# Hybrid encoder layer on eight cores: another order of ScalarE, VectorE and TensorE work in the recurrence's output pass

### Which function is being tuned?

```python
def hgrn2_bidirectional(hq, hi, hog, hf_fwd, hf_bwd, lb_fwd, lb_bwd, norm_g):
    q = silu(hq); v = hi                      # 4 heads, K = V = 128, S = 2048
    f = lb + (1.0 - lb) * sigmoid(fpre)       # for each direction
    k = (1.0 - lb) * sigmoid(-fpre); g = log(f)
    o = hgrn2_scan(q, k_f, v, g_f) + flip(hgrn2_scan(flip(q), flip(k_b), flip(v), flip(g_b)))
    o = o * lax.rsqrt(jnp.mean(jnp.square(o), axis=-1, keepdims=True) + RMS_EPS)
    return o.reshape(B, S, HG_V) * norm_g * jax.nn.silu(hog)
# S_t = diag(f_t) S_{t-1} + k_t v_t^T ; o_t = S_t^T q_t, in chunks
```

### Which lines change?

On TensorE the fourth projection group of the output gate goes from behind the outputs of step 3 to behind those of step 4. On ScalarE the squares and the root of block 1 go from behind `hg_X(h + 1, 1, 1)` to ahead of the gate's four evictions. On VectorE, in the passes of heads 0 to 2, the third scan pair goes from before the first normalisation in step 3 to behind the key product of step 4, the fourth from step 4 to step 6, between the mask and `hg_y(h, 1)`, and the second normalisation from behind to ahead of the key product of step 5. The order of head 3 is as before.

```diff
--- before.py
+++ after.py
@@ -1027,8 +1027,8 @@
                     if h < 3 and m < 3:
                         hg_proj(HGO, h, m)
                     hg_O(h, m)
-                    if h < 3 and m == 3:
-                        hg_proj(HGO, h, m)
+                    if h < 3 and m == 4:
+                        hg_proj(HGO, h, 3)
                     if h == 3:
                         hg_proj("mq", 3, 2 * m)
                         hg_proj("mq", 3, 2 * m + 1)
@@ -1371,11 +1371,11 @@
                     hg_sq(h, 0)
                     hg_rms(h, 0)
                     hg_X(h + 1, 0, 0)
+                    hg_sq(h, 1)
+                    hg_rms(h, 1)
                     for n in range(4):
                         hg_evict(HGO, h, n)
                     hg_X(h + 1, 1, 1)
-                    hg_sq(h, 1)
-                    hg_rms(h, 1)
                     hg_E(h + 1, 0, 0)
                     hg_E(h + 1, 1, 1)
                     hg_X(h + 1, 1, 0)
@@ -1704,23 +1704,30 @@
                             hg_qt(h, s - (3 if h >= 1 else 5), j)
                 for m in range(8):
                     hg_mask(h, m)
-                    if more and m in (1, 2):
+                    if not more:
+                        if m == 3:
+                            hg_on(h, 0)
+                        if m == 5:
+                            hg_y(h, 0)
+                            hg_on(h, 1)
+                        if m == 6:
+                            hg_y(h, 1)
+                        continue
+                    if m in (1, 2):
                         hg_scan(h + 1, *HALVES[m - 1])
-                    if m == 3:
-                        if more:
-                            hg_scan(h + 1, 1, 0)
+                    elif m == 3:
                         hg_on(h, 0)
-                    if more and m == 4:
+                    elif m == 4:
                         hg_kt(h + 1, 0, 0)
+                        hg_scan(h + 1, 1, 0)
+                    elif m == 5:
+                        hg_y(h, 0)
+                        hg_on(h, 1)
+                        hg_kt(h + 1, 1, 1)
+                    elif m == 6:
                         hg_scan(h + 1, 0, 1)
-                    if m == 5:
-                        hg_y(h, 0)
-                        if more:
-                            hg_kt(h + 1, 1, 1)
-                        hg_on(h, 1)
-                    if m == 6:
                         hg_y(h, 1)
-                    if more and m == 7:
+                    elif m == 7:
                         hg_kt(h + 1, 1, 0)
                 hg_on(h, 2)
             hg_y(3, 2)
```

### Where does the old version spend its time?

The page is one execution under the profiler, slowest core; times in us unless marked ns, Lnnn a source line. Parts: engine busy times, 40 slices in busy tenths (PEclk is TensorE's granted clock), DMA queues, the critical chain, the costliest instruction groups (busy, mean ns, idle before and its releaser), DMA issues.

```text
span 1263.5 us, 17626 instructions; the slowest of 8 cores (1253.0 to 1263.5 us)
## 1 busy us (share of the span) xinstructions
PE 1167.9 (92%) x7032; PEld 580.7 (46%) x7032; DVE 773.4 (61%) x1205; ACT 534.2 (42%) x943; POOL 176.7 (14%) x193
## 2 busy tenths in 40 slices
PE   5799959879787989999999999999999999999997
PEld 3344437445544545444444444444444444444443
DVE  6876558576767325444444459975374756653688
ACT  2577677486866447222222227741303021123332
POOL 1000000203122110444444330010000000000000
PEclk9999979989997989999999999999999999999998
DMA  7823420011105237433333247062422331210122
GB/s 168 236 90 98 122 66 2 10 26 18 18 9 108 68 43 173 93 75 75 74 75 74 73 118 199 1 100 34 67 34 34 48 53 34 34 34 1 51 100 116
DMA packets 43509, 90.10 MB, mean 71 GB/s; under 512 B 2722, under 2 KB 25634, under 8 KB 41764
## 3 DMA queue, kind: packets, MB, share of 16 engines
q0 software_dynamic: 30768, 39.85, 20.3%
q1 hardware_dynamic: 12660, 49.14, 11.1%
HBM read 115.71 MB, written 13.11 MB: 102 GB/s over the span
## 4 chain that ended last, share of the span: by engine, by line
PE 78%; ACT 11%; DVE 6%; DMA 3%; issue 2%; POOL 0%; SPq 0%; DVEq 0%; ACTq 0%; POOLq 0%
PE pp L1138 18%; PE pp L1149 17%; PE pp L1099 13%; PE pp L1104 7%; PE pp L894 6%; ACT big L1159 6%; PE pp L794 4%; PE pp L1121 3%; PE pp L891 2%; DVE big L1486 2%; ACT big L1269 2%; PE pp L848 2%; PE pp L790 2%; DMA big<-w_nv 1%; PE pp L787 1%
## 5 line engine op out<-in xcount | busy, mean ns | idle before, releaser
L1159 ACT ACTIVATE big<-pp 128x512 f32<-128x512 f32 (+6 forms) x476 | 316.4, 686 | 612.2 <-PE pp L1138 264.9
L1486 DVE TENSOR_TENSOR big<-pp,big 128x512 f32<-128x512 f32 (+2 forms) x480 | 319.4, 672 | 320.5 <-PE pp L1104 136.9
L1138 PE MATMUL pp<-big 128*128 128x512 bf16 x1024 | 224.0, 379 | 0.3 <-ACT big L1159 0.3
L1149 PE MATMUL pp<-big 128*128 128x512 bf16 x1024 | 222.5, 379 | 0.0
L1099 PE MATMUL pp<-big 128*128 128x512 bf16 x768 | 183.1, 382 | 1.2 <-ACT big L1159 1.2
L1149 PEld LDWEIGHTS pp<-big 128*128 128x128 bf16 x1024 | 100.2, 98 | 120.8
L1138 PEld LDWEIGHTS pp<-big 128*128 128x128 bf16 x1024 | 99.6, 98 | 118.5 <-ACT big L1159 0.5
L1099 PEld LDWEIGHTS pp<-big 128*128 128x128 bf16 x768 | 75.4, 98 | 92.7 <-issue 3.0
L894 PE MATMUL pp<-big 128*128 128x512 bf16 x448 | 111.4, 400 | 6.4 <-ACT big L1159 6.4
L1104 PE MATMUL pp<-big 128*128 128x512 bf16 x384 | 98.6, 379 | 0.0
L1159 ACT ACTIVATE big<-big 128x8 f32<-128x8 f32 (+4 forms) x76 | 74.4, 1022 | 22.9 <-DVE big L1765 17.4
(11 more groups left out here) (124 smaller groups left out, 1117.2 us busy)
## 6 DMA issues: line engine op xcount, KB each, us to landing
big<-x SPq DMA_DIRECT2D x32, 512.0 KB, 6.3
big<-w_ff POOLq DMA_DIRECT2D x16, 1024.0 KB, 8.3
y<-big SPq DMA_DIRECT2D x25, 512.0 KB, 2.6
big<-nab SPq DMA_DIRECT2D x8, 1232.0 KB, 5.3
big<-w_mg POOLq DMA_DIRECT2D x8, 768.0 KB, 7.3
big<-y SPq DMA_DIRECT2D x9, 512.0 KB, 16.2
big<-w_hgs POOLq DMA_DIRECT2D x16, 256.0 KB, 3.8
big<-lnp SPq DMA_DIRECT2D x6, 512.0 KB, 7.9
```

Source lines behind the costliest of these rows:

```text
L1138: pe.go(e.matmul(out=bk, lhsT=w1[g % 2][:, kc, fb * 128:(fb + 1) * 128], rhs=x1T[:, kc, tb * 512:(tb + 1) * 512], start=(kc == 0), stop=(k ...
L1149: pe.go(e.matmul(out=bk, lhsT=hT[g_ % 3][:, fb, i * 128:(i + 1) * 128], rhs=w2[g_ % 3][:, fb, hf * 512:(hf + 1) * 512], start=(g_ == g and ...
L1159: act.go(e.activation(out=out, in_=in_, func=func, scale=scale), s)
L1486: dve.go(e.tensor_tensor(out=out, in0=in0, in1=in1, op=op), s)
```

### How long did it take before?

| | |
|---|---|
| time, median of 3 runs | 1266.87 us (1266.65 to 1268.62) |
| profiled execution: span of the slowest core, core 0 | 1263.5 us |
| spans of the eight cores | 1253.0 to 1263.5 us |
| busy, share of the span | PE 92%, DVE 61%, ACT 42%, POOL 14% |
| mean granted TensorE clock, core 0 | 0.973 |
| output passes of heads 0, 1, 2 | about 252 to 280, 309 to 336, 366 to 393 us |
| PE busy in 262 to 274 us, granted clock | 6.54 us of 12, 0.85 |
| PE busy in 382 to 394 us, granted clock | 8.58 us of 12, 0.64 |
| one `hg_X` / table load / mask / `hg_y` in these passes | 1.06 / 1.28 / 0.67 / 0.75 us |
| `hg_sq` and `hg_rms` of one block together (first pass, 270.45 to 272.05 us) | 1.60 us |

### Faster or slower?

Run time went up by 0.58%.

The changed kernel takes 1274.09 us (median of 4 runs, 1271.86 to 1275.53); the kernel before took 1267.25 us beside it. The ratio is 1.0058 (95% interval 1.0046 to 1.0070), so the change costs about 7.4 us, 5.8 to 8.9. The forecast had 1271.0 us, a loss of 3.75 against 1267.25, or 4.1 against the 1266.87 that it started from.

The account below looks back on a forecast made before the run. No engine alone bounds the three output passes, but the chain across TensorE, ScalarE and VectorE up to the next block's transposes. Losses of 1.9 + 0.5 + 2.0 = 4.4 us, a little off for slack, gave 1271.0 us, range 1266.3 to 1274.5.

Parts of the forecast that it names:

- The wait for the second normalisation goes: Second output transposes on TensorE no longer wait for the second normalisation: 7.4 us in three passes, up to 3.3 each.
- The fourth projection group of the output gate starts 1.7 us later and still runs at the lower clock: TensorE, first pass: the group starts near 266.0 us instead of 264.27 and probably still takes 3.3 us.
- The strongest way to the other side: Fourth gate group at full clock, 1.9 instead of 3.3 us: 1265 us; faster by over 0.2% was given 0.08.
- ScalarE gets the time of the root back, VectorE does not; the key transposes slip: First pass: ScalarE regains 1.6 us, VectorE does not; next block's first transposes start near 277.5 us instead of 274.70.
- The passes lose 1.9, 0.5 and 2.0 us, 4.4 in all: Three output passes preparing a next block: 1.9, 0.5 (value evictions hide most) and 2.0 us, sum 4.4 us slower.
- Something (0.3 us) comes off for slack in the next blocks: Blocks after the output passes: their slack takes a little off the 4.4 us sum.
- The sum ends with the third pass's transposes: Third pass: transposes move from 389.44 to about 392 us, about 2 us, the last term of the sum.

### Why was the prediction right in direction and half the size?

The change makes the kernel 7.4 us slower (ratio 1.0058, 1.0046 to 1.0070). The main cause: on VectorE the fourth scan pair (2.4 us) now stands ahead of the second output product, which frees the PSUM bank for the next block's key transposes, and ahead of the last mask. With that one scan pair moved behind the last mask, and all else of the change kept, the kernel took 1.0008 times the time before (0.9991 to 1.0026): 6.3 of the 7.4 us were gone.

- **The wait for the second normalisation goes.** Right: 7.4 us of TensorE's idle time in the three passes came down to 1.1 us. It brought nothing, since a wait for the output product took its place (5.8 us, where the slowest core had none before).
- **The fourth projection group of the output gate starts 1.7 us later and still runs at the lower clock.** Right: 13.4 us after the pass's first mask instead of 11.9 (1.6 us later), and 3.5 to 3.6 us long on every core in the first pass, against 1.9 at full clock. The strongest way to the other side, that this group runs at the full clock and the kernel gets faster, did not happen in the changed kernel; but with only the VectorE part changed it did on two cores in the first pass, and the transposes came 1.7 us sooner there. The Trainium skill's page "TensorE: Matmul & The Clock Gate" (section "Wait — 56ns, not 53.3ns?") gives 427 ns from matmul to matmul at the low level and 216 ns at the full one for 512 columns. The traces agree: inside this group the matmuls start 427 ns apart in the changed kernel (3.50 us for all eight) and 216 ns apart where it took 1.90 us.
- **ScalarE gets the time of the root back, VectorE does not; the key transposes slip.** Right in place, and in size in the first pass: forecast 25.1 us after the first mask, measured 25.0 on the profiled core. In the third pass the transposes slipped 2.6 us in the median (22.4 to 25.0), where about 2 were forecast.
- **The passes lose 1.9, 0.5 and 2.0 us, 4.4 in all.** Right: medians of eight cores 1.9, 0.3 and 2.1, 4.3 in all.
- **Something (0.3 us) comes off for slack in the next blocks.** Wrong. From the first state product to the next pass's first mask it is 30.8 us in both kernels, for both blocks: nothing is absorbed.
- **The sum ends with the third pass's transposes.** Wrong, and this is the step that failed: what the late end of the third pass costs behind it was put at nothing, without a reason. The last outputs of the third pass also release a 4 MB weight load, and the memory tokens, for which TensorE waits, land behind it. The load went from 24.7 to 27.3 us after the first mask, TensorE's wait for the tokens from 2.9 to 4.0 us in the median of the cores (2.9 to 6.4 on the slowest ones), and the stretch behind it lost 1.0 us more, as the granted clock stood at its lower level for a part of it on six cores instead of one. Two experiments bear this out. With the load released earlier in both kernels, the changed one was 4.8 us behind the unchanged one (ratios 1.0014 and 0.9976) instead of 7.4, so the late load is worth some 2.6 us, though the intervals of the two gaps overlap a little. And with the old order in the third pass alone the ratio was 1.0004 (0.9989 to 1.0020): by the times that pass carries 6.8 us (4.4 to 9.4) of the loss, though it is only 2.1 us longer itself.

What stays open: how much of the loss beyond the passes is the later load itself and how much the cores' competition for memory at that moment; 5.6 us came back in the changed kernel where the medians of its trace have 3.8 + 1.0 us. Also why each half of the change alone costs only about half: the ScalarE and TensorE moves alone took 3.6 us more and the VectorE moves alone 3.9, though in their traces the fourth pass's first mask comes 5.5 and 7.2 us later after the first pass's than in the kernel before, 6.0 with the whole change. And why the first two passes' loss hardly shows in the time of the kernel with the old order in the third pass.

### What carries over to other kernels?

Before an instruction moves ahead of another on an in-order engine, list who waits for the second one, with the banks it frees and the loads it releases; here a 2.4 us scan that nobody needed soon went ahead of the product that opens the next block. A wait that disappears is worth only what the next-longest chain leaves: follow the chain to the next point that both orders must pass. And where a delay passes a stage's end, look at what is released there, as a large transfer that is released late costs again at the next wait.

### What did the runs show of the hardware?

- The same group of eight matmuls behind the same wait (2.12 and 2.13 us; the kernel with the VectorE moves alone) took 1.90 us in one pass and 3.59 in another of one core. Which of the two it gets moved the end of the pass by the full 1.7 us, and differs from core to core in one execution.
- The weight load of 4 MB (two issues of 1024 KB as stored) took 13.8 us from the first issue to the last landing on a core that reached the third pass early (core 5 of the changed kernel, first pass at 247.1 us), and 18.1 us on core 1, whose first pass began at 251.2 us, near those of three other cores. In the trace before it is 13.2 to 17.9 us. That the cores slow each other is an inference; no run tried it.
- A late transfer costs a second time through the clock. From the memory transposes to the next pass TensorE took 18.8 us on every core on which the granted clock stayed at the full level (seven cores of the kernel before, two of the changed one), and 19.7 to 20.4 us, with the same instructions, on the others (one and six), on which it stood at the lower level for a part. Two cores of the changed kernel in this stretch: granted clock 1.00 and 18.8 us, 0.92 and 19.7 us. The wait for the tokens ahead of it does not decide this by its length alone: behind 3.6 us of it one core of the kernel before kept the full clock, and behind 2.2 us one core of the kernel with the fourth scan pair behind the last mask had the lower one for a part. On the slowest core of either kernel the granted clock between 406 and 420 us was 1.00 before, with 2.9 us of that wait, and 0.76 after, with 6.4:

```profile
406.00:420.00 14.00, 7.18 (x53) 5.58 (x52) 7.39 (x14) 4.36 (x8) 2.49 (x2) 0.76 0.56 134
```

The columns are the stretch, its length, busy time and count of PE, PEld, DVE, ACT and POOL, granted clock, DMA share and GB/s. TensorE is busy for half of the 14 us, and part of that at the lower of its two levels; the two cores are some 5 us apart in their programs here, so this compares what surrounds the wait, not the same instructions.
